# Up-projection bias spread by GpSimd and added by VectorE, in a fused decoder layer with 32 experts

### Which function is being tuned?

```python
def expert_block(args):
    xe, e = args
    gu = xe @ w_up[e] + b_up[e]                       # 1024 -> 2048
    glu = jnp.minimum(gu[:, :D_FF], SWIGLU_LIMIT)     # 7.0
    lin = jnp.clip(gu[:, D_FF:], -SWIGLU_LIMIT, SWIGLU_LIMIT)
    act = glu * jax.nn.sigmoid(SWIGLU_ALPHA * glu) * (lin + 1.0)   # alpha 1.702
    return act @ w_down[e] + b_down[e]
...
x = x + moe(rmsnorm(x, norm_ffn), ...)
x = x + jax.nn.sigmoid(x @ w_ple_gate) * (p @ w_ple_proj)          # the embedding
```

### Which lines change?

The bias matmuls, the one-hot matrix and the up part of the table go. SyncE loads the two halves of one expert's b_up as two single rows, GpSimd spreads each over 128 partitions (partition_broadcast), and VectorE adds them as it reads PSUM. The lower half is added with 1.0 and limited in a further pass (clip). The upper half is no longer limited ahead of the swish: the product takes the minimum of the swish's output and the swish of 7.0. xT_low moves one place ahead of a w_lo. The embedding of tile 0 moves behind the last expert.

```diff
+    GLU_LIMIT = LIMIT / (1.0 + math.exp(-ALPHA * LIMIT))
...
+            bias_rows = sb("bias_rows", [P, FF], scope=s)
...
-            bias_hl = sb("bias_hl", [P, 2 * FF + D], F32R, scope=s)
+            up_bias = sb("up_bias", [P, 2 * FF], scope=s)
+            bias_hl = sb("bias_hl", [P, D], F32R, scope=s)
...
+            def load_bias(u, e):
+                if not (isinstance(u, int) and u == 0):
+                    sp.wait_ge(s_bl, sp.to_reg(u))
+                for h in range(2):
+                    sp.dma_start(bias_rows[32 * h:32 * h + 1, :],
+                                 b_up_rows[bass.ds(2 * e + h, 1), :]).then_inc(s_brow, 16)
+
             def step(J, e_up, e_dn):
+                load_bias(J + 1, e_up)
...
+                    load_bias(0, 0)
...
+            def spread_bias(u):
+                first = isinstance(u, int) and u == 0
+                landed = 32 * u + 32 if isinstance(u, int) else pool.to_reg(32 * u + 32)
+                gathered = 16 * u + 16 if isinstance(u, int) else pool.to_reg(16 * u + 16)
+                used = u if isinstance(u, int) else pool.to_reg(u)
+                stored = None if isinstance(u, int) and u <= 2 else pool.to_reg(16 * u - 32)
+                pool.wait_ge(s_xzero, 1)
+                pool.wait_ge(s_brow, landed)
+                pool.wait_ge(s_gather, gathered)
+                if stored is not None:
+                    pool.wait_ge(s_scat, stored)
+                if not first:
+                    pool.wait_ge(s_glu, used)
+                pool.partition_broadcast(up_bias[:, 0:FF], bias_rows[0:1, :]).then_inc(s_bg, 1)
+                pool.wait_ge(s_xzero, 1)
+                if not first:
+                    pool.wait_ge(s_lin, used)
+                pool.partition_broadcast(up_bias[:, FF:], bias_rows[32:33, :]).then_inc(s_bl, 1)
+
             def step(J):
+                spread_bias(J + 1)
                 pool.wait_ge(s_stage, J if isinstance(J, int) else pool.to_reg(J))
                 gather(J + 2, gather_col[:, 0:1])
                 scatter(J - 1)
...
             gather(0, token_of[:, 0:1])
+            spread_bias(0)
             gather(1, token_of[:, 1:2])
+            spread_bias(1)
             gather(2, token_of[:, 2:3])
...
-            for i in range(2):
-                act.dma_start(bias_raw[i * E:(i + 1) * E, 0:2 * FF], b_up[0]).then_inc(ld["bias"], 16)
...
-                act.activation(bias_hl[0:2 * E, 0:2 * FF], bias_raw[0:2 * E, 0:2 * FF], ACT.Copy)
...
-            act.wait_ge(s_ple0p, 1)
-            act.activation(ple0[:, 512:], ple_banks[:, 1, :], ACT.Copy).then_inc(s_ple0d, 1)
...
-                    if x == 1 and first:
-                        act.wait_ge(s_ple0p, 2)
-                        act.activation(ple0[:, 0:512], ple_banks[:, 0, :], ACT.Copy).then_inc(s_ple0d, 1)
...
+            for t in PORD[1:]:
+                ple_out(t)
...
+                            if xs == 0 and c == FF and lin_free is not None:
+                                pe.wait_ge(s_lin, lin_free)
...
-            def up_bias(u, half):
-                if half == 0:
-                    pe.wait_ge(s_oh, u + 1)
-                for c in range(half * FF, (half + 1) * FF, 512):
-                    pe.matmul(gu[:, c:c + 512], oh_up[:], bias_hl[:, c:c + 512], start=True, stop=False, skip_group_check=True)
-
             def up_start(u, late_low=False):
                 pe.wait_ge(s_xhi, u + 1)
                 if not late_low:
                     pe.wait_ge(s_xlo, u + 1)
                 pe.wait_ge(s_glu, u)
-                up_bias(u, 0)
-                pe.wait_ge(s_lin, u)
-                up_bias(u, 1)
...
-                hi_products(J, s, *up_args(c), late_low=late_low)
+                hi_products(J, s, *up_args(c), fresh=(c == 0), late_low=late_low, lin_free=lin_free)
...
-            up_bias(0, 0)
-            up_bias(0, 1)
-            embedding(ple_banks, 0, bs=(1,)).then_inc(s_ple0p, 1)
...
-            pe.wait_ge(s_gTd, 1)
-            embedding(ple_banks, 0, bs=(0,)).then_inc(s_ple0p, 1)
...
             b_down_sum(2)
+            tail_embedding(0)
             tail_embedding(4)
...
-            def bias_picks(u):
-
-                mlink(dve.tensor_copy(cur_expert[:], block_expert[:, bass.ds(u, 1)]))
-                dve.tensor_scalar(oh_up[:], bias_row[:, 0:1].to_broadcast([P, P]), cur_expert[:, 0:1], None,
-                                  ALU.is_equal).then_inc(s_oh, 1)
...
-                dve.tensor_scalar(glu[:], gu[:, 0:FF], LIMIT, None, ALU.min).then_inc(s_glu, 1)
-                dve.tensor_scalar(lin[:], gu[:, FF:], LIMIT, -LIMIT, ALU.min, ALU.max).then_inc(s_lin, 1)
+                dve.wait_ge(s_bg, u + 1)
+                dve.tensor_tensor(glu[:], gu[:, 0:FF], up_bias[:, 0:FF], ALU.add).then_inc(s_glu, 1)
+                dve.wait_ge(s_bl, u + 1)
+                dve.scalar_tensor_tensor(out=lin[:], in0=gu[:, FF:], scalar=1.0, in1=up_bias[:, FF:], op0=ALU.add,
+                                         op1=ALU.add).then_inc(s_lin, 1)
+
+            def clip(u):
+                dve.wait_ge(s_lin, u + 1)
+                dve.tensor_scalar(lin[:], lin[:], 1.0 + LIMIT, 1.0 - LIMIT, ALU.min, ALU.max).then_inc(s_clip, 1)
 
             def activation(u):
                 dve.wait_ge(s_gs, u + 1)
-                dve.wait_ge(s_lin, u + 1)
-                dve.scalar_tensor_tensor(out=lin[:], in0=lin[:], scalar=1.0, in1=glu[:], op0=ALU.add,
+                dve.wait_ge(s_clip, u + 1)
+                dve.scalar_tensor_tensor(out=lin[:], in0=glu[:], scalar=GLU_LIMIT, in1=lin[:], op0=ALU.min,
                                          op1=ALU.mult).then_inc(s_act, 1)
...
                         clamps(J + 1, STEP_CHUNKS * J + 2 * UP_CHUNKS)
-                        bias_picks(J + 2)
+                        xT_low(J + 2)
                     if x == 10:
-                        xT_low(J + 2)
+                        clip(J + 1)
                 activation(J + 1)
```

More of the change, by code:

```diff
@@ L18 @@
+import math
 from contextlib import ExitStack
@@ L102, in build @@
         over_i = sb("over_i", [P, 1], I32)
-        cur_expert = sb("cur_expert", [P, 1])
-        bias_row = sb("bias_row", [P, 1])
         half_neg = sb("half_neg", [P, 16])
@@ L107, in build @@
             w_out_hi1 = sb("w_out_hi1", [P, D], F32R, scope=s)
+        with ExitStack() as s:
+            bias_rows = sb("bias_rows", [P, FF], scope=s)
         ple0 = sb("ple0", [P, D])
@@ L111, in build @@
         with ExitStack() as s:
-            bias_hl = sb("bias_hl", [P, 2 * FF + D], F32R, scope=s)
+            up_bias = sb("up_bias", [P, 2 * FF], scope=s)
+            bias_hl = sb("bias_hl", [P, D], F32R, scope=s)
         with ExitStack() as s:
             gate_hi3 = sb("gate_hi3", [P, 2, D], F32R, scope=s)
-        sb("bias_hl_up", [P, 2 * FF])
+        sb("up_bias_kept", [P, 2 * FF])
         with ExitStack() as s:
             junk_t = sb("junk_t", [P, D], scope=s)
-        sb("bias_hl_dn", [P, D])
+        sb("bias_hl_kept", [P, D])
         with ExitStack() as s:
@@ L183, in build @@
             with ExitStack() as s2:
-                bias_raw = sb("bias_raw", [P, 2 * FF + D], scope=s2)
+                bias_raw = sb("bias_raw", [P, D], scope=s2)
             with ExitStack() as s2:
@@ L272, in build @@
             assert FF >= TT * TOPK * (E + OVER + 2)
-            oh_up = sb("oh_up", [P, P], F32R, scope=s)
-            sb("unused_picks", [P, P], scope=s)
+            sb("unused_picks", [P, 2 * P], scope=s)
             over_picks_b = sb("over_picks_b", [P, 2, TT, P], F32R, scope=s)
@@ L333, in build @@
         slot_cols = ps[:, 2, 0:E]
-        ple_banks = ps[:, 4:6, :]
         gates_banks = ps[:, 4:6, :]
@@ L391, in build @@
         s_route = sem("routing_ready")
-        s_bias_hi = sem("bias_hi")
-        s_bias = sem("bias_table")
+        s_bias_hi = sem("down_bias_hi")
+        s_bias = sem("down_bias_lo")
+        s_brow = sem("up_bias_rows_landed")
+        s_bg = sem("glu_bias_spread")
+        s_bl = sem("lin_bias_spread")
+        s_clip = sem("lin_clipped")
         s_bzero = sem("bias_table_zeroed")
@@ L423, in build @@
         s_sld = sem("slots_read")
-        s_ple0p = sem("first_embedding_done")
-        s_ple0d = sem("first_embedding_copied")
         s_gTp = sem("gates_transposed")
@@ L444, in build @@
         s_xlo = sem("xT_lo_ready")
-        s_oh = sem("bias_picks_ready")
         s_glu = sem("glu_ready")
@@ L495, in build @@
         BORD = (0, LAST, *range(1, LAST))
-        PLE_BANK = {1: 0, 2: 0, 3: 6, 4: 0}
+        PORD = (1, 2, 3, 0, 4)
+        PLE_BANK = {1: 0, 2: 0, 3: 6, 0: 4, 4: 0}
         BD_BANK = (2, 2, 2, 2, 6)
@@ L589, in load_dn @@
                                  "a p j n -> p (a j) n")).then_inc(ring[s % RING], 16)
+            b_up_rows = b_up.rearrange("a e (h n) -> (a e h) n", h=2)
+            def load_bias(u, e):
[4 more added lines that the diff above has]
```

(78 more changed lines are left out.)

### What does the profiler show before the change?

The page is one execution under the profiler, slowest core; times in us unless marked ns, Lnnn a source line. Parts: engine busy times, 40 slices in busy tenths (PEclk is TensorE's granted clock), DMA queues, the critical chain, the costliest instruction groups (busy, mean ns, idle before and its releaser), DMA issues.

```text
span 1423.6 us, 19576 instructions
## 1 busy us (share of the span) xinstructions
PE 1392.7 (98%) x6631; PEld 1146.6 (81%) x6631; DVE 1255.5 (88%) x1030; ACT 934.6 (66%) x634; POOL 216.8 (15%) x130
## 2 busy tenths in 40 slices
PE   7999999999999999999999999999999999999997
PEld 5898777888888888888888888888888888888665
DVE  5866488999999999999999999999999999999885
ACT  4313157777777777777777777777777777777522
POOL 3141000131111111111111111111111111111100
PEclk9999989999999999999999999999999999999998
DMA  7113487999999999999999999999999999999561
GB/s 264 60 63 117 149 300 295 373 354 371 372 374 369 371 374 370 370 370 368 370 368 368 371 368 374 371 371 374 375 373 374 371 371 374 367 375 361 198 233 59
DMA packets 94171, 457.35 MB, mean 321 GB/s; under 512 B 13314, under 2 KB 14894, under 8 KB 60213
## 3 DMA queue, kind: packets, MB, share of 16 engines
q1 hardware_dynamic: 84255, 437.50, 80.9%
q0 software_dynamic: 9360, 17.85, 3.3%
q10 hardware_dynamic: 526, 1.60, 0.5%
HBM read 451.76 MB, written 21.58 MB: 332 GB/s over the span
## 4 chain that ended last, share of the span: by engine, by line
PE 82%; DVE 1%; issue 1%; DMA 1%; ACT 1%; POOLq 0%; POOL 0%; DVEq 0%; ACTq 0%
PE ps L1401 49%; PE ps L1410 24%; PE ps L1563 2%; PE ps L1382 2%; PE ps L1389 2%; PE ps L1418 2%; DVE resid L2093 1%; DMA x_rows<-xn_rows,token_of 0%; PE ps L1556 0%; DMA expert_rows<-y_rows,scatter_col 0%; DMA raw<-expert_rows 0%; PE ps L1342 0%; ACT w_hi L937 0%; PE ps L1371 0%; DVE w_lo L1865 0%
## 5 line engine op out<-in xcount | busy, mean ns | idle before, releaser
L1865 DVE TENSOR_TENSOR w_lo<-raw,w_hi 128x2048 fp32r<-128x2048 f32 x384 | 867.8, 2286 | 58.0 <-PE ps L1410 57.5
L937 ACT ACTIVATE w_hi<-raw 128x2048 fp32r<-128x2048 f32 x384 | 732.3, 1916 | 213.4 <-PE ps L1401 174.5
L1401 PE MATMUL ps<-w_hi,xT_hi 128*128 128x512 f32 x1024 | 278.6, 394 | 3.2 <-ACT w_hi L937 2.0
L1401 PE MATMUL ps<-w_hi,xT_lo 128*128 128x512 f32 x1024 | 275.2, 391 | 0.0
L1410 PE MATMUL ps<-w_lo,xT_hi 128*128 128x512 f32 x1024 | 273.8, 389 | 0.0
L1401 PEld LDWEIGHTS ps<-w_hi,xT_lo 128*128 128x128 f32 x1024 | 192.7, 188 | 41.5
L1410 PEld LDWEIGHTS ps<-w_lo,xT_hi 128*128 128x128 f32 x1024 | 192.2, 188 | 40.1
L1401 PEld LDWEIGHTS ps<-w_hi,xT_hi 128*128 128x128 f32 x1024 | 190.0, 188 | 42.0 <-ACT w_hi L937 2.7
L774 POOL DMA_INDIRECT expert_rows<-y_rows,scatter_col x32 | 143.6, 4487 | 404.1 <-ACT y_rows L968 404.1
L1401 PE MATMUL ps<-w_hi,aT_hi 128*128 128x512 f32 x512 | 139.9, 395 | 0.0
L1401 PE MATMUL ps<-w_hi,aT_lo 128*128 128x512 f32 x512 | 136.8, 389 | 0.0
(11 more groups left out here) (297 smaller groups left out, 1199.2 us busy)
## 6 DMA issues: line engine op xcount, KB each, us to landing
raw<-in_w_up_dram SPq DMA_DIRECT2D x256, 1024.0 KB, 6.8
raw<-in_w_down_dram SPq DMA_DIRECT2D x128, 1024.0 KB, 7.7
raw<-in_w_ple_gate_dram SPq DMA_DIRECT2D x4, 1024.0 KB, 5.4
yk<-expert_rows SPq DMA_DIRECT2D x4, 1024.0 KB, 7.9
raw<-expert_rows SPq DMA_DIRECT2D x4, 1024.0 KB, 7.0
resid<-in_x_prompt_dram SPq DMA_DIRECT2D x4, 512.0 KB, 7.0
w_v_sb<-in_w_in_dram SPq DMA_DIRECT2D x2, 1024.0 KB, 7.7
w_z_sb<-in_w_in_dram SPq DMA_DIRECT2D x2, 1024.0 KB, 12.5
```

The costliest lines, as they stand in the source:

```text
L937: act.activation(w_hi[:, s % SPLIT, :], raw[:, slot(s), :], ACT.Copy).then_inc(s_hi, 1)
L1401: mm = pe.matmul(out[:, c:c + 512], (xh, xl)[xs], w_hi[:, s % SPLIT, base + c:base + c + 512], start=(fresh and xs == 0 and base == 0), st ...
L1865: dve.tensor_tensor(w_lo[:, s % SPLIT, :], raw[:, slot(s), :], w_hi[:, s % SPLIT, :].bitcast(F32), ALU.subtract).then_inc(s_lo, 1)
```

### How fast was the old version?

| | us |
|---|---|
| device time, median of 3 | 1425.4 |
| span of the profiled execution | 1423.6 |
| TensorE busy | 1392.7 (98%) |
| VectorE busy | 1255.5 (88%) |
| ScalarE busy | 934.6 (66%) |
| GpSimd busy | 216.8 (15%) |
| share of the four bias matmuls (L1418) in the chain that ended last | 2% |
| DMA, mean over the span | 321 GB/s |

### Did it help?

Faster: a run takes 1.7% less time than it did.

The kernel after takes 1401.95 us (median of 4, 1401.20 to 1402.61) against 1425.77 us before (median of 4, in the same comparison): ratio 0.983, 95% interval 0.9819 to 0.9841. The profiled execution has a span of 1400.0 us, 23.6 us less than before.

A forecast was written before the change was run, and what follows sets the result against it. TensorE was taken to set the expert loop's pace, with VectorE and DMA just keeping up: 1425.4 - 28.8 (bias matmuls) + 1 (moved embedding) = 1398, plus 2 for new waits, gives 1400 us, range 1394 to 1434.

The forecast's parts named there:

- TensorE sets the pace, and nothing fills the place of the 0.93 us: Expert loop: TensorE busy 35.40 us of a 35.40 us step; removing four bias matmuls takes 0.93 us off it.
- 31 steps lose the bias matmuls: Expert loop: 31 steps have the bias matmuls, so 31 x 0.93 = 28.8 us leave the path.
- The bias matmuls and half an embedding ahead of the loop lie beside the wait for the first gather and give nothing: Ahead of the loop: removing this TensorE work beside the first gather's wait gives no gain.
- The moved embedding adds about 1 us in the tail, and 2 us go to waits that appear: Tail: embedding adds about 1 us where TensorE and ScalarE have gaps; 2 us more added for new waits.
- The 2 us: Whole kernel: allowance added to the sum of 1398 us for waits that appear.
- the 3 us allowed: Additions to the forecast: about 1 us for the embedding in the tail and 2 us for waits that appear.
- VectorE has 33.9 us of work in 34.5: Loop step: VectorE's 33.01 us loses 0.29 (one-hot matrix), gains at most 1.2 (clip): 33.9 us, 0.6 left.
- DMA would stand at a share of 0.99, tight but under one: Expert loop: DMA share of 0.96 at 365 GB/s would rise to 0.99 in the shorter step.
- GpSimd could hold VectorE up for the length of each spread: 1436 us: Loop, strongest opposing case: two spreads cost w_lo 0.96 us each, kernel 1436 us; chance of slower 0.26.
- the forecast's own 35.8 us a step: Loop step if spreads hold VectorE for their whole length: 33.9 + 1.9 = 35.8 us of VectorE work.

### Why the forecast held, and which steps of it missed

The kernel went from 1425.77 to 1401.95 us, where 1400 was forecast. The main cause: TensorE sets the pace of the expert loop before and after, and a step fell from 35.40 to 34.46 us because its four bias matmuls are gone. 30 of the 32 sets lay on the path: 28.3 us. With these matmuls taken out of the kernel before, and VectorE's copy of the scatter's column of indices moved two chunks back, steps came at 34.44 us and the kernel took 1398.15 us, without any of the new work.

- **TensorE sets the pace, and nothing fills the place of the 0.93 us.** Right for this change: 0.94 us a step. But it does not follow from TensorE being full. With the matmuls alone taken out the kernel took 1416.98 us: a scatter of GpSimd took 9.30 us beside a row of five of VectorE's w_lo passes, and VectorE, whose next copy overwrites the scatter's indices, then waited 2.4 us in the mean for it to land. In the kernel after the scatter takes 1.5 us beside such a row. The spreads are not the reason (1.3 us without them); whether it is the other order on VectorE or GpSimd's waits stays open. The forecast had no term for this, and it could have cost two thirds of the gain; that it did not was luck.
- **31 steps lose the bias matmuls.** One too many: the second expert's bias matmuls stood where TensorE waits for w_hi (2.05 us before, 3.43 after). The 30 others give 28.3 us in place of 28.8.
- **The bias matmuls and half an embedding ahead of the loop lie beside the wait for the first gather and give nothing.** They lay beside that wait, but taking them out cost TensorE 1.9 us at the lower clock. It then idled 5.47 us, and the mean granted clock from 191 to 200 us was 0.52 in place of 0.81: the transposes took 1.94 us in place of 1.07, the first up projection 26.42 in place of 25.43. A gather that landed 0.53 us earlier hid part of it, so the front came 1.3 us later. With unread matmuls put back there the clock was 0.98 and the first up projection took 24.22 us. The other half of the embedding stood behind the first up projection, beside the wait for w_hi.
- **The moved embedding adds about 1 us in the tail, and 2 us go to waits that appear.** Behind the last scatter it is 0.87 us: sized without a row, the 1 us came out near. The 2 us had no source named, and more than that appeared. From the 30th scatter to the last it took 2.54 us longer: TensorE's transposes start 3.21 us after the last matmuls where it was 2.36, and the clock falls over that wait, so that the next four matmuls take 1.83 us in place of 1.17 and the eight behind them 4.61 in place of 3.60. Without the clip the distance was 3.25 us and without the spreads 3.23, so neither makes it; with only the bias matmuls gone and VectorE's copy moved it was 2.44, so the shorter step does not make it either. The profile puts it on TensorE's issue, and what in the changed kernel makes it longer is open. Front and end together took 4.7 us against the 3 us allowed. These 1.7 us and the 0.5 us of the 31st step are what put the time above 1400.
- **VectorE has 33.9 us of work in 34.5.** 33.28 us: the clip takes 0.68 us, not 1.2. By the Trainium skill, VectorE: DVE Perf Modes, section "What auto-detection actually checks", an operation with one source, source and destination in SBUF, and outer dimensions that are even or equal, can run at double rate. The 0.68 us for 1024 columns, against 1.22 for those that read PSUM or two tensors, agree. The kernel without the clip had the same steps (966.96 us for 28, 967.02 with it).
- **DMA would stand at a share of 0.99, tight but under one.** Under one it was: 0.96 at 379 GB/s, after 0.96 at 365 before. At the same step length it read 0.96 without the spreads and 0.98 with the bias matmuls alone gone and the copy moved, both at 382 GB/s. So the share did not follow the rate from run to run, and DMA held the step back in none of these.
- **GpSimd could hold VectorE up for the length of each spread: 1436 us.** (By the forecast's own 35.8 us a step it would be about 1438: 0.4 us more than 35.40, over 31 steps.) The mechanism is real and did not act. The spreads start when glu has been read and lie beside VectorE's reads of PSUM, so that one w_lo loses 0.2 us. With each spread made twice, the later ones beside w_lo and clip, VectorE lost 2.6 us a step, the step grew to 35.72 us and the kernel took 1443.14 us. The place of the spreads decides, not only their length; the forecast priced the spreads without saying beside what they would lie.

### What carries over to other kernels?

Taking work off a full engine gives its whole time only as far as the next engine's waits allow. Look for what comes just late enough now not to wait (here a copy that came 8 us behind a scatter) and would have to wait in a shorter step. Work of TensorE that lies in a wait was not free to remove here: the matmuls behind the longer gap ran at the lower clock. Fill such a gap, or count the slow matmuls. Put a GpSimd operation that reads SBUF beside VectorE operations that read PSUM, not beside those that read two SBUF tensors or one at double rate.

### What did the runs show of the hardware that was not expected?

- A spread of 1024 f32 columns over 128 partitions takes 1.29 us on GpSimd, 1.16 us from one to the next.
- The length of GpSimd's indirect scatter depends on VectorE. Beside a row of w_lo it took 1.3, 1.5, 2.7, 3.1, 4.45, 5.4 or 9.3 us in the kernels run here. From the third scatter to the 30th of every trace it ended 0.88 to 0.90 us after the end of a w_lo (in the kernel after 817.80 + 1.50 = 819.30, and the row's second w_lo ends at 818.41). Which w_lo it is differs, and not by where in the row the scatter starts: 0.48 us into the second of five it ended behind the fifth (9.30 us, with the bias matmuls alone taken out), and 0.47 us into the second of five behind that second (2.70 us, with the spreads doubled). What decides it is open.
- A gather took 1.02 us beside VectorE's read of PSUM and 2.06 us when a w_lo was under way, ending 0.9 us after it (808.92 + 2.06 = 810.98, w_lo ends at 810.07).
- A w_lo that starts in front of a spread makes the spread wait too: 3.31 us in place of 1.30.
